# Linear attention: state updates queued ahead of the preceding tile's outputs, six state slots, VectorE's scaling one round later

## The chip, the cores and the metric

The kernel runs on one core of a Trainium2 chip. The metric is the device time of one execution in microseconds (us), the median of several. Each engine (TensorE, VectorE, ScalarE, GpSimd, SyncE) works through its own queue in the order in which the program issues instructions to it, and the engines meet only at semaphores.

## The reference, cut to what matters

The reference is one layer of a hybrid decoder with a linear-attention group, a latent-attention group and a gated feed-forward. The change touches only the linear attention of the prompt: 1024 tokens in 16 chunks of 64, after a first tile of 16 meta tokens and 32 decode tokens.

```python
def step(s, inp):
    qi, ki, vi, gi = inp
    b = jnp.cumsum(gi, axis=2)
    b_last = b[:, :, -1:, :]
    b_mid = b[:, :, mid:mid + 1, :]
    o_inter = jnp.einsum('bhcd,bhde->bhce', qi * jnp.exp(b), s)
    att = jnp.einsum('bhid,bhjd->bhij', qi * jnp.exp(b - b_mid), ki * jnp.exp(b_mid - b))
    att = jnp.where(causal, att, 0.0)
    o_intra = jnp.einsum('bhij,bhje->bhie', att, vi)
    s_new = s * jnp.exp(b_last)[:, :, 0, :, None] + jnp.einsum(
        'bhcd,bhce->bhde', ki * jnp.exp(b_last - b), vi)
    return s_new, o_inter + o_intra
```

The output is then divided by its root mean square per head and multiplied by a gate: `og = rms_norm(o_gla, gla_norm_g) * gate`.

## The kernel before, in words

The linear attention (`pe_c`, `act_c`, `dve_c`, `pool_c`) stands after the input projection and ahead of the preparation of the latent attention (`pe_prep` and its partners). Tile 0 has 48 rows (decode and meta tokens); tiles 1 to 8 have 128 rows, two chunks each. Each engine has a loop over rounds i, written out by hand, and the order of the calls in the loop is the order on that engine.

TensorE, round i (lines 857 to 874): `scores(i)` (line 785, 4 matmuls), `turn_keys(i)` (line 795, the decayed keys transposed into a PSUM bank), `outputs(i-1)` (lines 819 and 832: masked scores times values, and queries times the state ahead of each chunk, into PSUM banks 4 and 5), `updates(i)` (line 805: 8 matmuls, keys times values, the increment of the state for both chunks, into banks 2 and 3), `turn_gated(i-2)` (line 771, the gated output transposed).

ScalarE, round i (lines 924 to 934): `kdt_copy(i)` (line 893: the transposed keys from PSUM to `kdt`), in rounds 5 and 6 one piece of a weight split (`uv_hi`, line 1115), `o_copy(i-1)` (line 902: banks 4 and 5 to `osb`, 2 instructions), `squares(i-1)` (lines 911 and 913: 4 squares with a sum each, every one waited for, and a short copy), `og_copy(i-2)` (line 879: the transposed gated output to `catT`).

VectorE, round i (lines 999 to 1009): `mask(i)` (line 946), `gated(i-1)` (line 969: `osb` times gate), `states(i)` (line 958: state = state x decay + increment, 4 instructions), in rounds 6 and 7 `uv_lo`, then `scale(i-1)` (line 977: the gated output times the reciprocal root). In the last round, 9, `scale_uq` (line 1251) stands where `states` was.

GpSimd makes that reciprocal root from the sums of `squares(i)` (lines 1015 and 1016).

The waits that matter: `outputs(i)` waits for `mask(i)`, for both halves of `o_copy(i-1)` and for the first state of `states(i)` (line 815). `updates(i)` waits for `kdt_copy(i)` (line 799) and for `states(i-1)`, which frees the banks. `gated(i)` waits for `o_copy(i)`, `scale(i)` for GpSimd's result, `turn_gated(i)` for `scale(i)`, `og_copy(i)` for `turn_gated(i)`. The states go round in four slots `sst`, and `states` waits for the outputs that read a slot (line 956).

After the loop TensorE runs the first pieces of the preparation (lines 1171 and 1164), then `turn_gated(8)` (line 1150), then the rest.

Of the kernel before, what the change touches and what calls it, by code (L numbers as in the profile page):

```python
# [14 lines left out]
P = 128  # L15
# [9 lines left out]
NT = 1 + SEQ // P  # L25
# [77 lines left out]
def build(nc, ins, outs):  # L103
    with ExitStack() as ctx:
# [3 lines left out]
        def at(name, shape, off, dt=F32):  # L108
            n = int(np.prod(shape[1:])) * 4
            assert off + n <= limit, (name, off, n, limit)  # L110
            return nc.alloc_sbuf_tensor_at(name, list(shape), dt, offset=base + off)
# [17 lines left out]
        E0 = 14688  # L129
# [584 lines left out]
        ogb = [at(f"ogb{i}", [P, 2, 2, GV], o) for i, o in enumerate((E0 + 17984, E0 + 47168))]  # L714
        sq_junk = at("sq_junk", [P, GV], E0 + 49216)
        orow = at("orow", [P, 2, 8], 8832)
        sst = [at(f"sst{i}", [P, 2, GV], E0 + 21440 + 1024 * i) for i in range(4)]

        gla_loaded = sem("gla_loaded")
        a_turned = sem("a_turned")  # L720
# [54 lines left out]
        def pe_c(pe):  # L775
            pe.wait_ge(group_out, len(groups))
            pe.wait_ge(decayed, 1)

            def scores(i):
                r, c = rows(i), col0(i)  # L780
                if i >= 1:
                    pe.wait_ge(att_masked, 2 * i)
                for h in range(GH):
                    p = GK * (h % 2)
                    last = nc.tensor.matmul(ps[0:r, h % 2, P * (h // 2):P * (h // 2) + r],
                                            kg[p:p + GK, h // 2, c:c + r], qg[p:p + GK, h // 2, c:c + r],
                                            start=True, stop=True)
                last.then_inc(att_done, 1)

            def turn_keys(i):  # L790
                r, c = rows(i), col0(i)
                if i >= 1:
                    pe.wait_ge(kdt_out, i)
                for m in range(2):
                    last = nc.tensor.transpose(ps[0:r, 6, P * m:P * m + P], kd[:, m, c:c + r], ident)
                last.then_inc(kd_turned, 1)

            def updates(i):
                pe.wait_ge(kdt_out, i + 1)
                for c in range(2):  # L800
                    if i >= 2:
                        pe.wait_ge(state_ready, 3 + 2 * (i - 2) + c)
                    for h in range(GH):
                        p = GK * (h % 2)
                        last = nc.tensor.matmul(ps[p:p + GK, 2 + c, P * (h // 2):P * (h // 2) + P],
                                                kdt[i % 2][CH * c:CH * c + CH, h // 2, p:p + GK],
                                                v_t[CH * c:CH * c + CH, i, P * h:P * h + P], start=True, stop=True)
                    last.then_inc(u_done, 1)

            def outputs(i):  # L810
                r, c0 = rows(i), col0(i)
                pe.wait_ge(att_masked, 2 * (i + 1))
                if i >= 1:
                    pe.wait_ge(osb_ready, 2 * i)
                    pe.wait_ge(state_ready, 2 + 2 * (i - 1) + 1)
                for m in range(2):
                    o = P * m
                    for e in range(2):
                        nc.tensor.matmul(ps[0:r, 4 + e, o:o + GV], att[i % 2][:, e, m, 0:r],
                                         v_t[:, i, P * (2 * m + e):P * (2 * m + e) + P], start=True, stop=False)  # L820
                    if i == 0:
                        for b in range(DEC_B):
                            for e in range(2):
                                p = GK * e
                                last = nc.tensor.matmul(ps[0:ROWS0, 4 + e, o:o + GV], qbz[p:p + GK, m, b, :],
                                                        s_in[p:p + GK, m, b, :], start=False, stop=b == DEC_B - 1)
                    else:
                        for c in range(2):
                            slot = (2 * (i - 1) + c) % 4
                            for e in range(2):  # L830
                                p = GK * e
                                last = nc.tensor.matmul(ps[CH * c:CH * c + CH, 4 + e, o:o + GV],
                                                        qb[p:p + GK, m, c0 + CH * c:c0 + CH * c + CH],
                                                        sst[slot][p:p + GK, m, :], start=False, stop=True)
                last.then_inc(o_done, 1)

            scores(0)
            turn_keys(0)
            pe.wait_ge(gla_zeroed, 4)
            pe.wait_ge(gla_loaded, 64)  # L840
            outputs(0)
            scores(1)
            turn_keys(1)
            for m in range(2):
                if m == 0:
                    pe.wait_ge(vz_ready, 1)
                else:
                    pe.wait_ge(vz_act, 1)
                    pe.wait_ge(osb_ready, 2)
                    pe.wait_ge(kdt_out, 2)  # L850
                for j, (s0, n) in enumerate(((0, 4), (4, 4), (8, 1))):
                    for hh in range(2):
                        p = GK * hh
                        last = nc.tensor.matmul(ps[p:p + GK, U_BANKS[m][j], 0:n * GV], kdt[0][0:ROWS0, m, p:p + GK],
                                                vz[m][:, s0:s0 + n, hh, :], start=True, stop=True)
                last.then_inc(u_done, 1)
            for i in range(1, NT + 1):
                if 3 <= i < NT:
                    scores(i)
                if i == 2:  # L860
                    pe.wait_ge(state_ready, 2)
                if 2 <= i < NT:
                    turn_keys(i)
                if 1 <= i - 1 < NT:
                    outputs(i - 1)
                if i < NT:
                    if i == 1:
                        pe.wait_ge(state_ready, 1)
                    updates(i)
                if i == 1:  # L870
                    scores(2)
                    turn_gated(pe, 0)
                if 1 <= i - 2 < NT:
                    turn_gated(pe, i - 2)
# [61 lines left out]
        def dve_c(dve):  # L936
# [13 lines left out]
            def states(i):  # L950
                for c in range(2):
                    dve.wait_ge(u_done, 2 + 2 * (i - 1) + c + 1)
                    n = 2 * (i - 1) + c
                    if n >= 3:

                        dve.wait_ge(o_done, 1 + (n - 3) // 2 + 1)
                    for m in range(2):
                        last = nc.vector.scalar_tensor_tensor(
                            out=sst[(n + 1) % 4][:, m, :], in0=sst[n % 4][:, m, :], scalar=ebl[:, m, 9 + n:10 + n],
                            in1=ps[:, 2 + c, P * m:P * m + P], op0=mult, op1=add)  # L960
                    last.then_inc(state_ready, 1)
                    dve.wait_ge(state_ready, 2 + n + 1)
# [36 lines left out]
            for i in range(2, NT + 1):  # L999
                if i < NT:  # L1000
                    mask(i)
                gated(i - 1)
                if i < NT:
                    states(i)
                else:
                    scale_uq(dve)
                if i in (6, 7):
                    uv_lo(dve, i - 6)
                scale(i - 1)

        def pool_c(pool):
            for i in range(NT):
                r = rows(i)
                pool.wait_ge(osum_ready, i + 1)
                pool_settle(nc.gpsimd.tensor_scalar(orow[0:r, i % 2, 4:8], orow[0:r, i % 2, 0:4], 1.0 / GV, EPS, mult, add))
                nc.gpsimd.tensor_tensor(orow[0:r, i % 2, 4:8], orow[0:r, i % 2, 4:8],
                                        mhalf[0:r, 0:4], ALU.pow).then_inc(orstd_ready, 1)
                if i == 0:
                    pool.wait_ge(state_ready, 2)
                    for m in range(2):  # L1020
                        pool.dma_start(outs["gla_sample"][:, 2 * m:2 * m + 2, :, :].rearrange("b h d e -> (h d) b e"),
                                       s_in[:, m, :, :]).then_inc(state_stored, 16)
            pool.wait_ge(state_ready, 2 + 16)
            pool.dma_start(outs["gla_prompt"][0].rearrange("(m h) d e -> (h d) m e", m=2),
                           sst[16 % 4][:, :, :]).then_inc(last_state_stored, 16)

# [2207 lines left out]
```

## Time and profile before

| | before |
|---|---|
| median of 3 runs | 1530.41 us (1527.59 to 1530.84) |
| span of the profiled execution, first to last instruction | 1524.3 us |
| difference between that median and that span (launch and end) | 6.1 us |
| TensorE busy | 1460.8 us, 96% of the span |
| VectorE busy | 1008.7 us, 66% |
| ScalarE busy | 665.9 us, 44% |
| GpSimd busy | 366.2 us, 24% |
| the stretch of the loop, line 795 of round 2 to line 771 of tile 8 | 265.29 to 306.76 us, 2.7% of the span |

A time of the profiled execution apart from its span is not listed; the table therefore puts the span beside the median. A round has no mark of its own in the trace. It is told by the first instruction of `outputs`, the first of line 819, of which there is one group of 4 at the start of each tile and a second group of 4 about 1 us later.

### The profile page before, as it was taken

How to read it: one execution, taken by the hardware profiler on the slowest of the kernel's cores; microseconds unless marked ns; L12 is line 12 of the kernel's file. 1: busy time of each engine (PE TensorE's matmuls, PEld its weight loads, DVE VectorE, ACT ScalarE, POOL GpSimd, SP SyncE). 2: the span in 40 equal slices, each digit the busy share in tenths (PEclk: the TensorE clock that was granted, in tenths of full speed). 3: DMA queues.
4: the chain of work that ended last, by engine and by line, in shares of the span. 5: the costliest groups of instructions: out<-in, count | busy, mean ns of one | idle time of the engine just before them, and what ended most of it. 6: DMA issues, size and time to landing. Idle time of an engine off the chain costs nothing.

```text
span 1524.3 us, 29123 instructions
## 1 busy us (share of the span) xinstructions
PE 1460.8 (96%) x11011; PEld 1248.2 (82%) x11011; DVE 1008.7 (66%) x1743; ACT 665.9 (44%) x1257; POOL 366.2 (24%) x395
## 2 busy tenths in 40 slices
PE   5999999899999999999999999999999999999995
PEld 5999998677666656566889999999999998678884
DVE  6733303766555555556678888888888895466687
ACT  2356322653465643334224555445555442435340
POOL 2110000210001024430111244443444442210006
PEclk9999999999999999999999999999999999999997
DMA  7221111110101147773223455555455548989562
GB/s 251 99 71 60 56 43 42 61 59 15 29 1 35 50 143 256 240 241 121 107 85 99 137 168 185 172 181 193 171 173 180 180 152 271 351 259 308 159 194 111
DMA packets 121349, 217.63 MB, mean 143 GB/s; under 512 B 10938, under 2 KB 67896, under 8 KB 118408
## 3 DMA queue, kind: packets, MB, share of 16 engines
q1 hardware_dynamic: 98138, 120.89, 24.9%
q0 software_dynamic: 22976, 95.43, 18.2%
q8 instruction: 62, 1.02, 0.3%
q14 instruction: 29, 0.24, 0.0%
q10 hardware_dynamic: 144, 0.07, 0.0%
HBM read 165.66 MB, written 50.69 MB: 142 GB/s over the span
## 4 chain that ended last, share of the span: by engine, by line
PE 84%; DVE 7%; issue 3%; ACT 2%; DMA 2%; POOL 1%; SPq 0%; DVEq 0%; ACTq 0%; POOLq 0%
PE ps L2401 9%; PE ps L2400 9%; PE ps L2399 9%; PE ps L215 7%; PE ps L217 7%; PE ps L216 7%; PE ps L1377 4%; PE ps L1741 3%; PE ps L3061 3%; PE ps L3062 3%; PE ps L3063 3%; PE ps L1762 3%; PE ps L1414 2%; PE ps L1788 2%; PE ps L1391 2%
## 5 line engine op out<-in xcount | busy, mean ns | idle before, releaser
L2399 PE MATMUL ps<-t_hi,op_hi 128*128 128x266 f32 (+1 forms) x672 | 191.5, 285 | 2.4 <-DVE gap_hi L2623 2.4
L2401 PE MATMUL ps<-t_hi,op_lo 128*128 128x266 f32 (+1 forms) x672 | 192.2, 286 | 0.0
L2400 PE MATMUL ps<-t_lo,op_hi 128*128 128x266 f32 (+1 forms) x672 | 192.0, 286 | 0.0
L2399 PE MATMUL ps<-h1T_hi,op_hi 128*128 128x266 f32 x504 | 143.4, 285 | 1.0 <-DVE gap_lo L2635 1.0
L2401 PE MATMUL ps<-h1T_hi,op_lo 128*128 128x266 f32 x504 | 144.1, 286 | 0.0
L2400 PE MATMUL ps<-h1T_lo,op_hi 128*128 128x266 f32 x504 | 143.4, 285 | 0.0
L2857 DVE TENSOR_TENSOR ring_lo<-d_raw,ring_hi 128x1024 fp32r<-128x1024 f32 x77 | 95.2, 1247 | 55.7 <-ACT ring_hi L2853 54.9
L2853 ACT ACTIVATE ring_hi<-d_raw 128x1024 fp32r<-128x1024 f32 x77 | 81.5, 1060 | 109.8 <-DMA d_raw<-t_res 58.0
L215 PE MATMUL ps<-w_hi,hT_hi 128*128 128x256 f32 (+2 forms) x448 | 126.1, 281 | 3.4 <-DVE hT_lo L338 3.4
L2399 PEld LDWEIGHTS ps<-t_hi,op_hi 128*128 128x128 f32 x672 | 126.8, 189 | 2.6 <-DVE gap_hi L2623 2.6
L2400 PEld LDWEIGHTS ps<-t_lo,op_hi 128*128 128x128 f32 x672 | 127.0, 189 | 0.0
L2401 PEld LDWEIGHTS ps<-t_hi,op_lo 128*128 128x128 f32 x672 | 126.7, 188 | 0.0
L216 PE MATMUL ps<-w_lo,hT_hi 128*128 128x256 f32 (+2 forms) x448 | 125.4, 280 | 0.0
L217 PE MATMUL ps<-w_hi,hT_lo 128*128 128x256 f32 (+2 forms) x448 | 125.3, 280 | 0.0
L3061 PE MATMUL ps<-ring_hi 128*128 128x512 f32 x308 | 121.6, 395 | 2.0 <-DVE ring_lo L2857 1.1
L3062 PE MATMUL ps<-ring_lo,ring_hi 128*128 128x512 f32 x308 | 120.1, 390 | 0.0
L3063 PE MATMUL ps<-ring_hi,ring_lo 128*128 128x512 f32 x308 | 119.9, 389 | 0.0
L2524 DVE TENSOR_TENSOR op_lo<-s_sum,op_hi 128x512 fp32r<-128x512 f32 x84 | 106.1, 1302 | 0.0
L1651 POOL DMA_INDIRECT ring_c<-in_cache_ckv,row_at x64 | 60.1, 939 | 160.1 <-PE ps L1762 46.7
L2426 ACT ACTIVATE op_hi<-s_sum 128x512 fp32r<-128x512 f32 x84 | 50.7, 629 | 104.5 <-PE ps L2401 75.6
L2399 PEld LDWEIGHTS ps<-h1T_hi,op_hi 128*128 128x128 f32 x504 | 95.2, 189 | 1.2 <-issue 1.2
L2400 PEld LDWEIGHTS ps<-h1T_lo,op_hi 128*128 128x128 f32 x504 | 95.0, 189 | 0.0
(391 smaller groups left out, 3679.0 us busy)
## 6 DMA issues: line engine op xcount, KB each, us to landing
f_raw<-in_w_ffn_in SPq DMA_DIRECT2D x88, 256.0 KB, 3.4
g_res<-gap_lo SPq DMA_DIRECT2D x22, 528.0 KB, 3.6
g_mix<-in_w_down POOLq DMA_DIRECT2D x11, 1024.0 KB, 5.3
t_res<-g_mix POOLq DMA_DIRECT2D x11, 1024.0 KB, 4.2
g_mix<-g_res POOLq DMA_DIRECT2D x11, 1024.0 KB, 5.3
s_res<-g_mix POOLq DMA_DIRECT2D x11, 1024.0 KB, 4.2
d_raw<-in_w_down SPq DMA_DIRECT2D x22, 512.0 KB, 6.6
d_raw<-s_res SPq DMA_DIRECT2D x44, 256.0 KB, 3.7
```

Of the source, the lines that this page charges most:

```text
L215: nc.tensor.matmul(out, ah, bh, start=start, stop=False)
L216: nc.tensor.matmul(out, ah, bl, start=False, stop=False)
L217: return nc.tensor.matmul(out, al, bh, start=False, stop=stop)
L2399: nc.tensor.matmul(o, ah, bh, start=FIRST_IN[q] and k == 0, stop=False, skip_group_check=again)
L2400: nc.tensor.matmul(o, ah, bl, start=False, stop=False, skip_group_check=again)
L2401: last = nc.tensor.matmul(o, al, bh, start=False, stop=k == 3, skip_group_check=again)
L2524: nc.vector.tensor_tensor(op_lo[q][:, :, :], OP_OF[q], op_hi[q][:, :, :].bitcast(F32), sub).then_inc(op_split, 1)
L2853: nc.scalar.activation(ring_hi[m % RING][:, :], d_raw[raw_slot[m]][:, 0:1024], ACT.Copy).then_inc(d_high, 1)
L2857: nc.vector.tensor_tensor(ring_lo[m % RING][:, :], d_raw[raw_slot[m]][:, 0:1024], ring_hi[m % RING][:, :].bitcast(F32), sub).then_inc(d_sp ...
L3061: nc.tensor.matmul(b, ah, bh, start=j == 0 and not again, stop=False, skip_group_check=again)
L3062: nc.tensor.matmul(b, ah, bl, start=False, stop=False, skip_group_check=again)
L3063: last = nc.tensor.matmul(b, al, bh, start=False, stop=j == NJ - 1, skip_group_check=again)
```

## The change

Three things in the four functions of the loop. On TensorE `updates(i)` is issued ahead of `outputs(i-1)`. The slots of the states become six, the two new ones at addresses that are free in this stage, and the wait of `states` on `outputs` is moved back by one tile. On VectorE the order of a round becomes `mask(i)`, `states(i)`, `scale(i-2)`, `uv_lo`, `gated(i-1)`; `scale_uq` and `scale(8)` follow the loop. ScalarE's and GpSimd's order is as before. No instruction and no DMA is added or dropped.

```diff
-        sst = [at(f"sst{i}", [P, 2, GV], E0 + 21440 + 1024 * i) for i in range(4)]
+        STATES = 6
+        sst = [at(f"sst{i}", [P, 2, GV], E0 + o) for i, o in enumerate((21440, 22464, 23488, 24512, 14912, 15936))]
...
-                            slot = (2 * (i - 1) + c) % 4
+                            slot = (2 * (i - 1) + c) % STATES
...
                 if 2 <= i < NT:
                     turn_keys(i)
-                if 1 <= i - 1 < NT:
-                    outputs(i - 1)
                 if i < NT:
                     if i == 1:
                         pe.wait_ge(state_ready, 1)
                     updates(i)
+                if 1 <= i - 1 < NT:
+                    outputs(i - 1)
...
-                    if n >= 3:
-
-                        dve.wait_ge(o_done, 1 + (n - 3) // 2 + 1)
+                    if n >= STATES - 1:
+
+                        dve.wait_ge(o_done, 1 + (n + 1 - STATES) // 2 + 1)
...
             for i in range(2, NT + 1):
                 if i < NT:
                     mask(i)
-                gated(i - 1)
-                if i < NT:
                     states(i)
-                else:
-                    scale_uq(dve)
+                if i >= 3:
+                    scale(i - 2)
                 if i in (6, 7):
                     uv_lo(dve, i - 6)
-                scale(i - 1)
+                gated(i - 1)
+            scale_uq(dve)
+            scale(NT - 1)
...
-                           sst[16 % 4][:, :, :]).then_inc(last_state_stored, 16)
+                           sst[16 % STATES][:, :, :]).then_inc(last_state_stored, 16)
```

## Rows read from the trace of the kernel before

**Rows 1.** The page: the span of the profiled execution.
```profile
span 1524.3 us, 29123 instructions
```

**Rows 2.** Stretches: length, busy time (count) by engine, PE clock, DMA share.
```profile
276.70:295.40 18.70, 16.98 (x216) 12.36 (x217) 13.88 (x42) 14.74 (x55) 5.65 (x10) 1.00 0.03 9
```

**Rows 3.** Chain of work that ended last, 276 to 286 us: start, length, what.
```profile
279.14 0.39 ACT osb L902
...
281.85 1.02 POOL orow L1016
...
285.34 0.35 DVE sst L958
285.83 0.68 PE ps L819 x4
```

**Rows 4.** Timeline, TensorE, first matmuls of `outputs` of tiles 2 and 8.
```profile
271.87 0.68 PE L819 MATMUL ps<-v_t,att 128*128 128x128 f32 x4 [0.60 <-DVE sst L958]
...
299.75 0.68 PE L819 MATMUL ps<-v_t,att 128*128 128x128 f32 x4 [1.16 <-DVE sst L958]
```

**Rows 5.** Timeline, one round, TensorE and ScalarE: start, length, what.
```profile
276.71 0.68 PE L819 MATMUL ps<-v_t,att 128*128 128x128 f32 x4 [0.24 <-DVE sst L958]
...
277.13 0.37 ACT L893 ACTIVATE kdt<-ps 128x256 f32<-128x256 f32 x1
...
278.61 0.67 PE L805 MATMUL ps<-v_t,kdt 64*64 64x128 f32 x16
...
278.86 0.66 ACT L902 ACTIVATE osb<-ps 128x256 f32<-128x256 f32 x2 [1.36 <-PE ps L832]
279.21 0.42 PEld L771 LDWEIGHTS ps<-consts,ogb 128*128 128x128 f32 x4 [0.17 <-issue]
...
281.39 0.67 ACT L879 ACTIVATE catT<-ps,vcol 128x512 f32<-128x512 f32 x1
...
281.96 0.37 ACT L893 ACTIVATE kdt<-ps 128x256 f32<-128x256 f32 x1
```

**Rows 6.** Waits, 240 to 345 us: who waited for whom, total us, times, longest.
```profile
PE ps L819 <- DVE sst L958: 2.5, 5, 1.2
```

**Rows 7.** Timeline of tile 1 and tile 2's key copy, at the half clock.
```profile
266.02 0.38 ACT L893 ACTIVATE kdt<-ps 128x256 f32<-128x256 f32 x1 [6.69 <-PE ps L795]
266.02 1.19 PE L819 MATMUL ps<-v_t,att 128*128 128x128 f32 x4
...
269.41 0.85 PE L805 MATMUL ps<-v_t,kdt 64*64 64x128 f32 x16
269.70 0.66 ACT L902 ACTIVATE osb<-ps 128x256 f32<-128x256 f32 x2 [3.30 <-PE ps L832]
...
272.54 0.37 ACT L893 ACTIVATE kdt<-ps 128x256 f32<-128x256 f32 x1
```

**Rows 8.** Timeline, end of the loop and first pieces after it.
```profile
301.90 0.66 ACT L902 ACTIVATE osb<-ps 128x256 f32<-128x256 f32 x2 [1.12 <-PE ps L832]
...
302.59 0.69 DVE L969 TENSOR_TENSOR ogb<-osb,gate_t 128x512 f32<-128x512 f32 x1 [0.22 <-ACT osb L902]
...
305.03 0.35 DVE L1251 TENSOR_SCALAR w_uqr<-w_uq_sb,vcol 128x256 f32<-128x256 f32 x1
...
306.01 0.69 DVE L977 TENSOR_TENSOR ogb<-ogb,orow 128x512 f32<-128x512 f32 x1 [0.63 <-POOL orow L1016]
...
306.76 0.42 PEld L771 LDWEIGHTS ps<-consts,ogb 128*128 128x128 f32 x4 [1.82 <-DVE ogb L977]
```

**Rows 9.** Stretches around TensorE's pauses, columns as in the second group.
```profile
262.00:265.30 3.30, 2.25 (x29) 1.92 (x29) 3.26 (x13) 0.00 (x0) 0.00 (x0) 0.65 0.57 159
265.30:269.40 4.10, 4.06 (x26) 2.91 (x28) 2.07 (x8) 0.38 (x1) 1.85 (x2) 0.50 0.55 156
...
298.00:302.00 4.00, 2.67 (x29) 1.81 (x28) 2.28 (x7) 2.73 (x12) 1.20 (x2) 1.00 0.03 6
303.00:307.00 4.00, 2.45 (x23) 2.08 (x23) 3.33 (x10) 3.89 (x14) 2.01 (x3) 1.00 0.00 0
```

More of the change, by code:

```diff
@@ L953, in states @@
                     n = 2 * (i - 1) + c
-                    if n >= 3:
-                        dve.wait_ge(o_done, 1 + (n - 3) // 2 + 1)
+                    if n >= STATES - 1:
+                        dve.wait_ge(o_done, 1 + (n + 1 - STATES) // 2 + 1)
                     for m in range(2):
                         last = nc.vector.scalar_tensor_tensor(
-                            out=sst[(n + 1) % 4][:, m, :], in0=sst[n % 4][:, m, :], scalar=ebl[:, m, 9 + n:10 + n],
+                            out=sst[(n + 1) % STATES][:, m, :], in0=sst[n % STATES][:, m, :], scalar=ebl[:, m, 9 + n:10 + n],
                             in1=ps[:, 2 + c, P * m:P * m + P], op0=mult, op1=add)
```

## The prediction

> **What bounds the kernel now.** I read the page first: TensorE is busy 96% of a span of 1524.3 us [rows 1], so whatever delays TensorE delays the end, unless a later wait for something else takes the delay up. In the chain of waits I found no such wait for long after this loop; behind the loop the chain runs over TensorE and the copies that feed it. So I need only the shift of TensorE at the end of the loop, which is where `turn_gated(8)` starts: 306.76 us [rows 8].
>
> Inside the loop TensorE is busy 16.98 of 18.70 us, 91% [rows 2]. What it waits for shows in the waits: 2.5 us in all, five times, for the state of line 958 [rows 6]. The chain of waits shows why: from one `outputs` at 276.71 us [rows 5] through the copy of line 902, the squares, GpSimd's root, VectorE's `scale`, `mask`, `gated` and the first `states` to the `outputs` two tiles on, at 285.83 us [rows 3]. That is a ring of 9.12 us over two rounds, 4.56 each. From tile 2 to tile 8 it is (299.75 - 271.87) / 6 = 4.65 us a round [rows 4]. The change goes at this ring: `states` no longer stands behind `gated` and behind the root's round trip.
>
> The reader should look at ScalarE next. One round of it [rows 5]: the copy `osb` starts at 278.86, four squares and the short copy follow, the copy `catT` at 281.39, and the next key copy at 281.96, so 3.10 us from `osb` to `kdt`. It is in series with nothing today, because the key copy isn't needed until `outputs` is over: in the round shown `outputs` starts at 276.71, the key copy only at 277.13, and `updates`, which needs it, at 278.61. The key copy lands 0.42 + 0.37 = 0.79 us after `outputs` has begun, and `outputs` is its cover.
>
> **The change part by part.**
>
> *Updates ahead of outputs on TensorE.* No work is added; the 8 matmuls of `updates` take 279.21 - 278.61 = 0.60 us to the next instruction, as before [rows 5]. But `updates(i)` waits for `kdt_copy(i)`, and now `outputs(i-1)` is queued behind that wait, and behind it `turn_gated(i-2)`, `scores(i+1)` and `turn_keys(i+1)`. The key copy of tile i stands on ScalarE behind `o_copy(i-2)`, `squares(i-2)` and `og_copy(i-3)`, and those need `outputs(i-2)`. So a new ring closes, over a single round: key copy, updates, outputs, `osb`, squares, `catT`, next key copy. Its terms:
>
> - key copy itself 0.37 us [rows 5];
> - signal to TensorE: ScalarE to TensorE isn't shown alone here; the nearest is VectorE to TensorE, line 977 ending at 306.70 and line 771 starting at 306.76, 0.06 us, and TensorE's own gap to an instruction that waits for nothing new is 0.17 [rows 5, 8]. I take 0.10;
> - updates 0.60;
> - outputs, first matmul to the start of `osb`: 278.86 - 276.71 = 2.15 us;
> - `osb` to the next key copy 3.10 us [rows 5].
>
> Sum: 6.32 us a round, against 4.65. Can TensorE be the later one? Its own work in a round is 2.50 us of outputs and updates (279.21 - 276.71) and what is left of the mean round, 4.65 - 2.50 = 2.15, for the transposes and scores, waits included. In the new order those 2.15 us lie beside ScalarE's 3.10, so about 1 us or more of new idle time stays, all told 6.32 - 4.65 = 1.67 us per round more than before.
>
> *Six slots and the later wait.* With four slots `states(i)` in its new place could wait for outputs that TensorE issues behind `updates(i)`; with six it waits for outputs of an earlier round, done by then. It costs nothing: no instruction is added.
>
> *VectorE's order.* `states(i)` (4 instructions) now follows `mask(i)`, and `scale(i-2)` has a root that GpSimd finished a round ago, so VectorE's waits for the root vanish. That takes off the old ring, worth at most TensorE's 2.5 us of waits [rows 6], and nothing of it is seen while the new ring is longer. `turn_gated(i-2)` needs `scale(i-2)`, which now follows `updates(i)` and `states(i)`; the cover is `outputs(i-1)` (2.15 us), longer than four state instructions and a scale. If that cover were gone, `catT` could be late by some tenths.
>
> *Start of the loop.* The key copy of tile 2 ends at 266.40 [rows 7]. Tile 1's outputs, which began at 266.02, now follow it: 266.40 + 0.10 + 0.85 (line 805 there, partly at the half clock) = 267.35. Before, outputs to `osb` took 269.70 - 266.02 = 3.68 us, as the clock was granted at 0.50 from 265.3 to 269.4 [rows 7, 9]. I take half of it at that rate until about 269.2 and half of 2.15 at the full clock: `osb` at 270.3; if the clock stays low to the end, 271.0. To tile 3's key copy it is 272.54 - 269.70 = 2.84 [rows 7], so 273.1 to 273.9; then 0.37 + 0.10 + 0.60: outputs of tile 2 at 274.2 to 274.9. I take 274.5.
>
> *Rounds.* Outputs of tile 7: 274.5 + 5 x 6.32 = 306.1. Its `osb` at 308.25. The last round has no key copy, so `outputs(8)` starts as soon as `osb` of tile 7 is out, and ScalarE is ready for the next `osb` 3.10 us on: 311.35, against 301.90 [rows 8]. Shift so far 9.45 us.
>
> *End.* From `osb` of tile 8 to `scale(8)` it was 306.01 - 301.90 = 4.11 us. Now `scale(7)` can't start before 308.25 + 4.11 = 312.36; behind it (0.65 us) stand `gated(8)` and the six `scale_uq`, 305.38 - 302.59 = 2.79 us [rows 8]: 315.8, while the root would allow 311.35 + 4.11 = 315.46. So `scale(8)` is 0.3 us later still, and the shift of `turn_gated(8)` is 9.8 us, to about 316.5.
>
> **The sum.** 1524.3 + 9.8 = 1534.1 us of span. The median of the runs shown is 6.1 above that span; with the same on top, 1540.2 us, 0.64% slower. Bounds: the signal between 0.06 and 0.2 us over six rounds (-0.2, +0.6), the start (-0.3, +0.4), a few tenths of lateness of `catT` in each round (+1.5), the copies after the loop catching up some of it (-1.5). The shown runs spread over 3.25 us, so a median may sit 1.5 us off either way.
>
> **Rivals.**
>
> *The copy is covered, and the old ring's end is the gain.* Then TensorE's 2.5 us of waits go: 1530.4 - 2.5 = 1527.9 us, faster. It decides by whether ScalarE has its key copy out when TensorE arrives: `osb` to the end of the key copy would have to fit into TensorE's transposes and scores, 3.47 against at most 2.15 us. Against it: every one of these durations stands in the rows, and both queues are in order. 4%.
>
> *TensorE falls to the half clock.* More pauses, about 2 us of 6.3, might bring the clock down as at 262 to 269 us, where it was granted at 0.65 and then 0.50 after stretches of small matmuls and waits [rows 9]. Outputs to `osb` would be 3.68 for 2.15 us [rows 5, 7], updates about 0.3 more: 1.8 us by six rounds is 11 more, 1551 us. Against it: in 298 to 302 and 303 to 307 us TensorE was busy 2.67 and 2.45 of 4 us at a clock of 1.00 [rows 9], no less idle than the new loop. The Trainium skill, TensorE: Matmul & The Clock Gate, "A second HAM failure mode: psum-queue depth-cycling", says that short pauses between groups of matmuls can make the clock swing between its two levels; by that rule this rival would happen. The two stretches named speak against it so far. 8%.
>
> *The delay is taken up later*, by slack in the preparation or by a load that bounds a later stage whatever TensorE does: 1530 to 1534 us. For it: the chain has single waits for loads late in the kernel. Against: those loads are themselves issued after work of the same chain. 6%.
>
> **Chances and range.** The forecast has 82%. Its own range is 1537.5 to 1543 us. For 8 in 10 I keep that and widen it on both sides for the sizes I estimated: 1536.5 to 1544.5. A measurement of this kernel tells about 0.2% (3 us) from no change. Faster by more: 4%; within: 6%; slower by more: 90%.
>
> **What would show it.** In the new profile: first matmuls of line 819 per tile about 6.3 us apart; the idle time of TensorE ahead of line 805, released by ScalarE's line 893, some 1 to 2 us a round; no wait of line 819 for line 958; VectorE without waits for line 1016; ScalarE's key copy directly behind `catT` with no idle time between; the clock at 1.00 after 270 us; line 771 of tile 8 at about 316.5 us and everything behind shifted alike. Rounds of 4.4 us would prove the ring wrong; matmuls of twice the length would be the clock; a shift of 10 us at the end of the loop with the end of the span unmoved would be the third rival.

## The result, and the profile after

The change makes the kernel slower: 1542.28 us median (1538.74 to 1545.93) against 1530.38 (1527.59 to 1530.84), ratio 1.0082, 95% interval 1.0066 to 1.0099. The forecast was 1540.2 with 1536.5 to 1544.5.

The profiled execution is the slowest of the four: its own time is 1545.93 us beside a span of 1544.2, so 1.7 us lie around the span. In every run listed with both, the difference is 1.7 us as well (1538.81 and 1537.1, 1525.91 and 1524.2). The 6.1 us which the prediction put there, from the median of before and the span of one other execution, were then 1.7 us of launch and end and 4.4 us of run-to-run difference: the execution of before that was profiled was a short one, of about 1526.0 us by this reckoning (its own time isn't listed).

The page after; the head line and TensorE's clock over the 40 slices:

```profile
span 1544.2 us, 29122 instructions
PE 1474.8 (96%) x11011; PEld 1257.2 (81%) x11011; DVE 1009.5 (65%) x1743; ACT 666.5 (43%) x1257; POOL 365.8 (24%) x395
PEclk9999999699999999999999999999999999999998
```

No instruction was added, but TensorE's busy time grew by 14.0 us (from 1460.8): 12.4 us of it in the loop (35.26 us there before, 47.65 now), where the same matmuls last longer at a mean clock of 0.70 in place of 0.95. The 6 in the eighth slice is the loop. The next rows are the waits of the loop after the change, 262 to 322 us (total, times, longest), which answer to [rows 6]:

```profile
ACT osb L903 <- PE ps L833: 27.0, 7, 4.9
DVE ogb L970 <- ACT osb L903: 11.5, 7, 3.2
PEld ps L806 <- ACT kdt L894: 10.9, 7, 2.2
DVE sst L959 <- PE ps L806: 10.5, 7, 2.4
PE ps L806 <- ACT kdt L894: 8.6, 7, 1.9
```

`outputs` no longer waits for a state. TensorE waits 8.6 us in seven waits for the key copy of line 894, ScalarE waits in turn for TensorE's outputs (line 833), and VectorE for both. The ring reads in order of time in the chain of work that ended last, one round at the full clock, 305 to 312 us (start, length, what):

```profile
304.97 0.67 ACT catT L880
305.63 0.28 ACT kdt L894
305.92 0.04 issue
305.96 0.69 PE ps L806 x16
306.64 0.64 PE ps L820 x4
307.29 0.38 PE ps L833 x8
307.67 0.64 PE ps L820 x4
308.31 0.42 PE ps L833 x8
...
308.75 0.02 ACT osb L903
...
309.03 0.39 ACT osb L903
...
309.44 0.41 ACT sq_junk L912 x2
...
311.29 0.67 ACT catT L880
311.96 0.28 ACT kdt L894
```

Copy to `catT`, key copy, updates, outputs, `osb`, squares, `catT`, key copy: the six terms of the prediction in their order, with nothing of VectorE or GpSimd among them. The timeline of ScalarE shows the rounds by their key copies:

```profile
282.56 0.38 ACT L894 ACTIVATE kdt<-ps 128x256 f32<-128x256 f32 x1
...
290.88 0.37 ACT L894 ACTIVATE kdt<-ps 128x256 f32<-128x256 f32 x1
...
297.21 0.37 ACT L894 ACTIVATE kdt<-ps 128x256 f32<-128x256 f32 x1
...
305.53 0.37 ACT L894 ACTIVATE kdt<-ps 128x256 f32<-128x256 f32 x1
...
311.86 0.37 ACT L894 ACTIVATE kdt<-ps 128x256 f32<-128x256 f32 x1
```

The distances are 8.32, 6.33, 8.32 and 6.33 us; the two ahead of them are 8.16 and 8.31. 6.32 was forecast. The long ones are rounds at the half clock, as the stretches show (length, busy time of PE, PEld, DVE, ACT, POOL, then the clock):

```profile
278.00:282.00 4.00, 4.00 (x26) 2.71 (x25) 0.99 (x3) 2.38 (x12) 0.00 (x0) 0.50 0.00 0
...
290.00:294.00 4.00, 3.22 (x42) 2.04 (x42) 2.80 (x9) 1.75 (x6) 1.20 (x2) 0.94 0.00 0
...
298.00:302.00 4.00, 4.00 (x40) 2.85 (x32) 2.50 (x6) 0.10 (x1) 0.11 (x1) 0.50 0.02 4
...
306.00:310.00 4.00, 4.00 (x53) 2.88 (x54) 3.06 (x7) 1.18 (x5) 0.43 (x1) 1.00 0.00 0
```

Before, the clock was back at 1.00 from 270 us on:

```profile
270.00:274.00 4.00, 3.40 (x55) 2.49 (x49) 2.07 (x6) 2.76 (x13) 1.23 (x2) 1.00 0.42 86
```

Here it is at 0.50 from 266 to 290 us, and again from 298 to 302. `turn_gated(8)` starts at 323.82 us instead of 306.76: 17.1 us later. The span is 19.9 us longer; the other 2.8 lie behind the loop. From `turn_gated(8)` to the end of the span it was 1217.5 us before and is 1220.4 here; in the fourteen profiles of this case it is 1215.8 to 1220.4, whatever the delay of the loop (1216.9 in the one whose loop ends latest, experiment 5), so 2.8 us there say nothing of the change.

### The profile page after: what moved, and what is told of

It reads as the page before. It is cut to its first block, busy times and chain, and to the rows that moved or that the text cites. A ratio compares the mean times of both kernels' runs of the same rounds, so it can differ in the third digit from the quotient of the medians.

```text
span 1544.2 us, 29122 instructions
## 1 busy us (share of the span) xinstructions
PE 1474.8 (96%) x11011; PEld 1257.2 (81%) x11011; DVE 1009.5 (65%) x1743; ACT 666.5 (43%) x1257; POOL 365.8 (24%) x395
## 4 chain that ended last, share of the span: by engine, by line
PE 85%; DVE 6%; issue 3%; ACT 3%; DMA 2%; POOL 1%; SPq 0%; DVEq 0%; ACTq 0%; POOLq 0%
PE ps L2402 9%; PE ps L2401 9%; PE ps L2400 9%; PE ps L215 7%; PE ps L217 7%; PE ps L216 7%; PE ps L1378 4%; PE ps L1742 4%; PE ps L3062 3%; PE ps L3063 3%; PE ps L3064 3%; PE ps L1763 3%; PE ps L1415 2%; PE ps L1789 2%; PE ps L1392 2%
```

## The experiments

Each is compared with the kernel before on the same chip. "Round" is the distance between the first matmuls of `outputs` of successive tiles at the full clock.

| | kernel | median us | ratio to before (95%) | round us |
|---|---|---|---|---|
| | the change | 1542.28 | 1.0082 (1.0066 to 1.0099) | 6.33 |
| 1 | TensorE's order alone | 1544.74 | 1.0101 (1.0078 to 1.0124) | 6.32 |
| 2 | VectorE's order alone | 1539.12 | 1.0066 (1.0043 to 1.0088) | 6.02 |
| 3 | change, keys turned and copied early | 1528.01 | 0.9996 (0.9982 to 1.0010) | 4.5 |
| 4 | change, filler matmuls | 1539.96 | 1.0069 (1.0045 to 1.0093) | 6.32 |
| 5 | change, `catT` copied twice | 1547.67 | one run | 7.05 |
| 6 | before, `catT` copied twice | 1528.14 | one run | 4.65 |
| 7 | as 3, gated output turned a round later | 1526.69 | 0.9977 (0.9965 to 0.9989) | 4.06 |
| 8 | as 2, gated output turned a round later | 1523.81 | 0.9948 (0.9929 to 0.9968) | 3.94 |
| 9 | before, gated output turned a round later | 1532.36 | 1.0011 (0.9998 to 1.0024) | 4.75 |
| 10 | the change again | 1540.52 | 1.0063 (1.0040 to 1.0086) | 6.33 |
| 11 | as 4 again, beside 10 | 1538.03 | 1.0052 (1.0031 to 1.0072) | 6.33 |
| 12 | change, gated output turned a round later | 1545.94 | one run | 6.33 |

### 1 and 2: the two orders, one at a time

The first takes VectorE's loop from the kernel before, the second TensorE's.

```diff
 # 1: VectorE, in the kernel of the change
-                    states(i)
-                if i >= 3:
-                    scale(i - 2)
...
+                gated(i - 1)
+                if i < NT:
+                    states(i)
+                else:
+                    scale_uq(dve)
...
+                scale(i - 1)
-            scale_uq(dve)
-            scale(NT - 1)
 # 2: TensorE, in the kernel of the change
+                if 1 <= i - 1 < NT:
+                    outputs(i - 1)
                 if i < NT:
...
                     updates(i)
-                if 1 <= i - 1 < NT:
-                    outputs(i - 1)
```

Expected of 1: 

> TensorE's order and the six slots of the change, VectorE's order as in the kernel before. Theory A (a ring over one round through ScalarE's key copy, which now stands ahead of outputs on TensorE's queue): still 6.33 us from one tile's outputs to the next at the full clock and 8.3 at the half clock, about 1540 us, 0.5 to 0.9% slower than before. Theory B (it is VectorE's new order, the scaling a round later and the gating at the end of the round, that delays): rounds back at 4.5 to 4.8 us and 1530 us.

Expected of 2: 

> VectorE's order and the six slots of the change, TensorE's order as in the kernel before (outputs ahead of updates). Theory A: the key copy is covered by outputs again and the old two-round ring through the root is gone too, so TensorE's own work is the bound: rounds of 4.2 to 4.4 us, 1.5 to 2.5 us faster than before, 1528 us. Theory B: rounds above 6 us, about 1540 us.

TensorE's order alone makes the round of 6.32 us and the whole of the loss, as theory A has it. The loss, 1.01%, is even above the 0.5 to 0.9% expected; its interval overlaps that of the change. But VectorE's order alone is nearly as slow, with rounds of 6.02 us as long as the clock stays at 1.00 and of 7.2, 6.4 and 7.1 us from 284 to 305 us, where it falls (0.75 from 290 to 294 us, 0.57 from 302 to 306). There theory A's numbers (4.2 to 4.4 us, 1528) were wrong, and theory B's (above 6, about 1540) fit. The timeline of TensorE in the second kernel:

```profile
276.53 0.66 PE L772 MATMUL ps<-consts,ogb 128*128 128x128 f32 x4 [2.01 <-DVE ogb L978]
...
279.86 0.67 PE L806 MATMUL ps<-v_t,kdt 64*64 64x128 f32 x16
...
282.54 0.66 PE L772 MATMUL ps<-consts,ogb 128*128 128x128 f32 x4 [2.01 <-DVE ogb L978]
```

`turn_gated(i-2)` waits 2.01 us in each round for `scale(i-2)`. In VectorE's new order that scale stands behind `states(i)`, and `states(i)` behind `updates(i)`, which TensorE has just issued: a second ring over one round, updates, states, scale, turn, scores, keys, outputs, updates. In the full change the same dependence exists; it is hardly seen because `outputs` (2 us) stands between `updates` and `turn_gated`. Both kernels keep the six slots of the change; no run takes the slots alone.

### 3: the key copy taken out of the ring

```diff
-                if i == 2:
-                    pe.wait_ge(state_ready, 2)
-                if 2 <= i < NT:
-                    turn_keys(i)
                 if i < NT:
...
                     updates(i)
+                if 2 <= i and i + 1 < NT:
+                    turn_keys(i + 1)
                 if 1 <= i - 1 < NT:
                     outputs(i - 1)
                 if i == 1:
                     scores(2)
                     turn_gated(pe, 0)
+                    pe.wait_ge(state_ready, 2)
+                    turn_keys(2)
...
-                if 2 <= i < NT:
-                    kdt_copy(i)
+                if i + 1 < NT:
+                    kdt_copy(i + 1)
```

Expected: 

> The change, but each tile's keys are turned on TensorE and copied on ScalarE one step earlier: turn_keys(i+1) stands between updates(i) and outputs(i-1), and the key copy of tile i+1 ahead of the output copy of tile i-1. The ring through squares and key copy is cut with everything else as in the change. Theory A: no wait of updates for the key copy, rounds of 4.2 to 4.4 us, 1528 us. Theory B (updates ahead of outputs costs in itself, whatever the copy does): rounds above 5 us, over 1533 us.

The loss of 0.8% is gone: 0.9996. With everything else of the change in place, it is enough to turn and copy the keys one step earlier, the copy ahead of the squares. The order of updates and outputs is that of the change, so the loss was where the keys are turned and copied, not that order in itself. The time is the 1528 us expected, but the round isn't 4.2 to 4.4: from `outputs` of tile 3 at 278.00 us to that of tile 5 at 287.05 it is 9.05 over two. The chain of work that ended last, two rounds of it:

```profile
284.93 0.66 PE ps L772 x4
285.58 0.65 PE ps L786 x8
286.23 0.61 PE ps L806 x16
286.84 0.37 PE ps L796 x2
287.21 0.45 PE ps L820 x4
...
289.40 0.39 ACT osb L903
...
292.12 1.02 POOL orow L1017
...
293.23 0.70 DVE ogb L978
...
293.98 0.66 PE ps L772 x4
```

The squares, the root and the scale are back in the chain, now through `turn_gated`, which holds up everything that TensorE has behind it: 293.98 - 284.93 = 9.05 us. The old ring of 9.12 us had been replaced by another of nearly the same length.

### 4, 10 and 11: what the low clock is worth

```diff
+            def fill(n):
+                for _ in range(n):
+                    nc.tensor.matmul(ps[:, 4, 0:P], ident, consts[:, 0:128], start=True, stop=True)
...
                 if 2 <= i < NT:
                     turn_keys(i)
+                    pe.wait_ge(osb_ready, 2 * (i - 1))
+                    fill(5)
```

Expected of 4: 

> The change with 5 matmuls of 128x128 f32 that nobody reads in each round, where TensorE waits for the key copy (about 1.6 us of the 2 us of that wait at the full clock). Theory A with the clock as a second cause: the rounds stay at 6.3 us, but the granted clock is 1.00 from about 275 us on where the change alone had 0.50 to 0.94 until 306 us, so the median falls from 1542 to about 1538 and the runs lie within 2 us of one another. Theory C (the clock is not moved by the pauses): the clock falls as in the change and the fillers cost up to 1 us a round at the half clock, over 1543 us.

Expected of 10: 

> The change itself once more, beside the fillers on the same chip. 1540 to 1544 us; rounds of 6.3 us where the clock is at 1.00, 8.3 where it is at 0.50.

Expected of 11: 

> The change with the 5 filler matmuls in each wait for the key copy, beside the change on the same chip. If the pauses bring the clock down and that costs time: 2 to 4 us faster than the change beside it. If the clock in the loop costs nothing at the end: within 1 us of it.

With the fillers every round behind the first is 6.32 or 6.33 us, and in both of their profiles the clock stays at 1.00 from 270 us to the outputs of tile 8, where the change has long stretches at 0.50. The stretches of the change (10) and of the change with fillers (11), columns as above:

```profile
270.00:280.00 10.00, 7.68 (x67) 5.26 (x66) 3.71 (x11) 3.93 (x17) 1.22 (x2) 0.67 0.45 149
280.00:290.00 10.00, 8.21 (x65) 5.62 (x64) 4.85 (x15) 4.87 (x23) 1.21 (x2) 0.63 0.01 2
290.00:300.00 10.00, 8.00 (x71) 5.64 (x72) 3.53 (x11) 5.24 (x18) 2.40 (x4) 0.66 0.00 0
```

```profile
270.00:280.00 10.00, 8.43 (x96) 6.52 (x94) 5.08 (x15) 6.01 (x26) 1.55 (x4) 1.00 0.46 152
280.00:290.00 10.00, 8.77 (x108) 6.53 (x108) 5.39 (x15) 4.67 (x18) 2.09 (x3) 1.00 0.01 2
290.00:300.00 10.00, 8.38 (x102) 6.54 (x100) 5.69 (x16) 6.69 (x26) 2.40 (x4) 1.00 0.00 0
```

On one chip the change took 1540.52 us (1537.74 to 1541.06), with fillers 1538.03 (1537.61 to 1538.65), so by these medians the low clock in the loop costs some 2.5 us, and the ring without it the rest, 1538.03 - 1530.03 = 8.0 us. The sizes are rough: the intervals of the two ratios overlap, and in experiment 4 the change with fillers is 1539.96 - 1529.01 = 10.95 us above its kernel before. That the fillers make the runs alike didn't hold: they spread over 1.0 us here, but over 4.2 in experiment 4 (1537.96 to 1542.19), more than the 2 us expected. In the two profiles the difference is larger at the end of the loop, 322.85 - 316.66 = 6.2 us for `turn_gated(8)`, and only 2.1 us in the span (1538.6 and 1536.5). The other 4 lie behind the loop: from `turn_gated(8)` to the end it is 1215.8 us in 10 and 1219.8 in 11, the shortest and the second longest of all fourteen profiles; even in the kernels whose loop isn't longer than before it ranges from 1217.5 (before) to 1219.7 (7). So the pair doesn't show that later stages take the clock's delay up. Whether it costs 2.5 or 6 us stays open.

So work that nobody reads keeps the clock up and ends the loop earlier; that it makes the whole kernel faster is likely, not certain. It isn't a remedy, since the waits that it fills remain.

### 5 and 6: one more copy on ScalarE

```diff
                 if 0 <= i - 2 < NT:
+                    if i > 2:
+                        act.wait_ge(og_turned, i - 1)
+                        c = col0(i - 2)
+                        act_settle(nc.scalar.activation(catT[:, 0:GH, c:c + P], ps[:, 7, :].rearrange("p (h t) -> p h t", h=GH),
+                                             ACT.Identity, scale=vcol[:, V_ROWS["gla_norm"]:V_ROWS["gla_norm"] + 1]))
                     og_copy(act, i - 2)
```

Expected of 5: 

> The change with the copy to catT done twice per round on ScalarE (0.67 us and the wait for it, about 0.7 us more between squares and key copy). Theory A (every ScalarE term between osb and key copy is on the ring): each round at the full clock grows by about 0.7 us, from 6.33 to 7.0, 8.3 to 9.0 at the half clock. Theory B (ScalarE has slack in the change): rounds stay at 6.33 us.

Expected of 6: 

> The kernel before with the same second copy to catT. Theory A: the key copy lands some 1.5 us after outputs has begun, outputs is 1.9 us, so it is still covered and the mean round stays at 4.6 to 4.8 us. Theory B (ScalarE's sum of work is what counts in either order): the round grows by about 0.7 us here too.

Key copies of the fifth kernel (5), then first matmuls of `outputs` of tiles 2 and 8 of the sixth (6):

```profile
291.81 0.38 ACT L894 ACTIVATE kdt<-ps 128x256 f32<-128x256 f32 x1
...
298.86 0.38 ACT L894 ACTIVATE kdt<-ps 128x256 f32<-128x256 f32 x1
```

```profile
272.21 0.68 PE L819 MATMUL ps<-v_t,att 128*128 128x128 f32 x4 [0.47 <-DVE sst L963]
...
300.10 0.68 PE L819 MATMUL ps<-v_t,att 128*128 128x128 f32 x4 [1.16 <-DVE sst L963]
```

In the change the round at the full clock is 7.05 us, 0.72 longer. In the kernel before, the same copy costs nothing that one run shows: 4.65 us a round as in [rows 4], and its 1528.14 us lie among those of before. ScalarE has at least 0.7 us a round to spare in one order and nothing in the other, with the same instructions.

### 7, 8, 9 and 12: the gated output turned one round later

```diff
-                if 1 <= i - 2 < NT:
-                    turn_gated(pe, i - 2)
+                if 1 <= i - 3 < NT:
+                    turn_gated(pe, i - 3)
+            turn_gated(pe, NT - 2)
...
-                if 0 <= i - 2 < NT:
-                    og_copy(act, i - 2)
+                if 0 <= i - 3 < NT:
+                    og_copy(act, i - 3)
+            og_copy(act, NT - 2)
```

Expected of 7, the third kernel with this edit: 

> As the third kernel (keys turned and copied early), and the gated output is turned and copied one round later: turn_gated(i-3) and og_copy(i-3) in round i. The third kernel left a ring of 9.05 us over two rounds, in which turn_gated waits for scale. If that ring was its bound, TensorE's own work is what is left: rounds of 4.2 to 4.3 us against 4.6, 2 us faster than the third, 1526 us, 0.1 to 0.2% under before. If not, rounds stay at 4.6.

Expected of 8, the second kernel with it: 

> VectorE's order and the slots of the change, TensorE's order as before (outputs ahead of updates), and the gated output turned and copied one round later. In the second kernel turn_gated(i-2) waited 2.01 us a round for scale(i-2), which stood on VectorE behind states(i) and so behind updates(i). If that wait is the whole of its loss, it is gone here: rounds of 4.2 to 4.4 us against 6.0, 1526 to 1528 us. If something else in VectorE's order delays, rounds stay above 5 us and the time near 1537.

Expected of 9, the kernel before with it: 

> The kernel before with only the turning and copying of the gated output one round later. The chain of the kernel before runs from outputs over the root and scale, mask, gated and states to outputs two tiles on, and turn_gated is not in it. So the rounds should stay at 4.5 to 4.7 us and the time within 2 us of before; if the late turn alone gives what the eighth kernel gave, it will be 6 us faster and VectorE's order had no part in that.

Expected of 12, the change with it: 

> The change with the gated output turned and copied one round later. The ring osb, squares, catT, key copy, updates, outputs has the same terms (the copy to catT is now that of an older tile), so rounds stay at 6.33 us at the full clock and 8.3 at the half clock, about 1540 us. Were turn_gated part of what binds, the round would be shorter by up to 0.6 us.

The eighth is the fastest of all, 1523.81 us, ratio 0.9948 (0.9929 to 0.9968), better than both kernels of this case. TensorE has no wait left in the middle of its loop. Its timeline, first matmuls of `outputs`, and a stretch:

```profile
278.87 0.61 PE L820 MATMUL ps<-v_t,att 128*128 128x128 f32 x4
...
282.81 0.61 PE L820 MATMUL ps<-v_t,att 128*128 128x128 f32 x4
...
286.75 0.61 PE L820 MATMUL ps<-v_t,att 128*128 128x128 f32 x4
```

```profile
282.00:286.00 4.00, 4.00 (x56) 3.12 (x58) 3.46 (x11) 3.82 (x15) 1.31 (x2) 1.00 0.02 4
```

3.94 us a round, with TensorE busy all the time and ScalarE 3.82 of 4: both are near their limit. The other three say what it takes. VectorE's order alone loses 0.66% (2), the late turn alone gains nothing (9: the ring through root, scale, mask, gated and states is untouched, 4.75 us a round), together they gain 0.5%. In the order of the change (12) the late turn gives nothing either: 6.33 us, since the key copy's ring has no `turn_gated` in it. With the key copy moved as well (7) it does: 4.06 us and 0.9977. Which loop binds came out as expected in all four, the sizes not everywhere: the rounds of 7 and 8 are shorter (4.06 and 3.94 for 4.2 to 4.3 and 4.2 to 4.4), and 8 is 2 us faster than expected. The likely reason is that I had taken TensorE's own work from rounds that still held waits, which no run separates. 9 is just outside what was expected (4.75 us a round for 4.5 to 4.7, 2.3 us slower for at most 2), and the one run of 12 took 1545.94 us for about 1540.

## Why the prediction was right or wrong

- **The bound before**: right. The ring over two rounds through the root and `scale` set the pace, and TensorE's work alone is less: 3.94 us a round once the rings are gone (8), against 4.65.
- **The new ring**: right, in its place and its size. 6.32 us forecast, 6.33 measured in the full-clock rounds of every profile with this order (1, 4, 10, 11, 12 and the change). Experiments 1, 3 and 5 tie it to the key copy: TensorE's order alone makes it, turning and copying the keys one step earlier removes it, and a second copy to `catT` of 0.67 us lengthens it by 0.72. The signal from ScalarE to TensorE, guessed at 0.10, is 0.04 in the chain; updates, taken at 0.60, shows as 0.69 there, and outputs at 2.15 as 2.11. These three misses cancel.
- **Start and end of the loop at a clock that stays**: right where the clock stays. With fillers (11) `turn_gated(8)` starts at 316.66 us; the forecast was about 316.5. In the other profile with fillers (4) the clock falls at the end of the loop (0.52 from 314 to 318 us) and it is 318.98.
- **The clock**: wrong. It was held to be a rival with 8%, because two stretches of before with as much idle time had kept a clock of 1.00 [rows 9]. In all four profiled executions with TensorE's new order and neither fillers nor a second copy (the change twice, 1 and 12) the clock stays at or returns to 0.50 inside the loop, for three rounds of 8.0 to 8.3 us in place of 6.33. The price per round was well sized, 1.8 forecast, 1.99 measured; what failed was to take two single pauses as evidence for a loop that pauses in every round, and to expect the clock to come back at 269 us from the low stretch that every kernel has there. In the change it came back at about 290 us and then fell again. The Trainium skill, TensorE: Matmul & The Clock Gate, "A second HAM failure mode: psum-queue depth-cycling", says that short pauses between groups of matmuls can make the clock swing between its two levels. The trace of the change agrees (0.50, 0.94, 0.50 and 1.00 in the four stretches above), that of before after 270 us doesn't show it. The rival as priced (all rounds slow, 1551 us) didn't happen, nor did the forecast alone: it is a mixture, by the medians of 10 and 11 8.0 us of ring and 2.5 us of clock.
- **Launch and end**: wrong. 6.1 us were added; they are 1.7. The sum against the profile would have read 1524.3 + 9.8 + 1.7 = 1535.8, for an execution as short as the profiled one. Taking the difference to the median made up for that without my knowing it, and so the total came within 2.1 us of the result. That it came so near with the clock's part left out is in part luck too: 9.8 us were forecast, the change was 11.9 above before here and 10.5 in experiment 10, and the ring with the clock held up 8.0 (11) or 10.95 (4).
- **VectorE's order**: half wrong. It was said to take the old ring away and to cost nothing under `outputs` as cover, and a lost cover was priced at "some tenths". Experiment 2 takes the cover away: 2.01 us a round. In the change it doesn't alter the round (6.33 us with it, 6.32 without, 1), as forecast, but the edit isn't harmless by itself.
- **The rival "the copy is covered"**: refuted for the change, whose updates wait for the copy. Its price isn't borne out either. Experiment 3 meets its condition, and shows 1 us less in the median; the interval (down to 0.9982) would admit the 2.5 us, but the trace shows a ring of 9.05 us in place of the one of 9.12. The waits moved from the states to the turned output. Only with that moved too (7, 8) does the gain appear, and then it is more, 3 and 6 us; TensorE's other short gaps go as well in 8, where it is busy all of 282 to 286 us.
- **The rival "taken up later"**: not seen. The shift of 17.1 us in the profile at the end of the loop is 19.9 in the span, and in each of the thirteen profiles beside that of before the shift of the span is that of `turn_gated(8)` within 3 us, with no trend to a smaller one.

## What to carry to other kernels

Ahead of swapping two blocks on one engine's queue, list for each what it waits for, and follow that release back through the order of the other engine: a copy that was needed late stood behind long work at no cost, and the swap made the whole of that work serial with TensorE. When a ring is cut, work out the next longest one at once, and look at who else reads the moved result: both halves of this change were slower alone, and one of them was worth 0.5% once the reader of its late result was moved too. A loop on TensorE that pauses in every round should be priced at both levels of its clock.

## What the runs showed of the hardware that was not expected

- Five unread matmuls of 128x128 f32 in each pause kept the granted clock at 1.00 (2.4 GHz) from 270 to 300 us, where it otherwise stood at a mean of 0.63 to 0.67, most of the time at 0.50 (1.2 GHz); the median was 2.5 us lower.
- At the half clock one round grew from 6.33 to 8.32 us: only TensorE's part of it, updates 0.69 to 1.15 and the four groups of outputs 2.08 to 3.62 us in the chain, 2.0 together. ScalarE's part was the same.
- Executions of the kernel before spread over 9.3 us on one chip (1525.01 to 1534.28, 13 runs), with mean granted clocks of 0.986 to 0.992; the span of a single profile can be 4 us from the median.
